# Reordering a mixer layer's second half: the sample's attention first, all of the prompts' outputs last

**Profiler page.** How to read it: one execution, slowest core, us unless ns; L and a number is a source line. 1 busy time by engine, 2 the same in 40 slices (tenths; PEclk the granted TensorE clock), 3 DMA queues, 4 the chain that set the end, 5 groups by cost and what they waited for, 6 DMA issues and landing times.

```text
span 306.4 us, 4981 instructions; the slowest of 8 cores (300.0 to 306.4 us)
## 1 busy us (share of the span) xinstructions
PE 222.8 (73%) x1591; PEld 115.5 (38%) x1613; DVE 168.1 (55%) x294; ACT 134.1 (44%) x221; POOL 88.9 (29%) x112
## 2 busy tenths in 40 slices
PE   0015113599998998999957998989988878689820
PEld 0003101266445453545523544344443534445400
DVE  0003305954386243739999587454882646747563
ACT  0053023653572264556822262715653936943411
POOL 8600000000000323434784362703741311530303
PEclk9998555599999999999995999978999899969995
DMA  6999999999950176300931831907807904302403
GB/s 154 205 167 158 214 233 153 145 194 225 163 161 0 14 125 99 75 36 34 167 41 37 126 116 44 157 8 213 129 3 104 165 7 139 139 2 70 187 22 137
DMA packets 27838, 35.00 MB, mean 114 GB/s; under 512 B 4831, under 2 KB 21410, under 8 KB 27812
## 3 DMA queue, kind: packets, MB, share of 16 engines
q0 software_dynamic: 20032, 17.33, 41.4%
q1 hardware_dynamic: 7780, 17.34, 18.0%
HBM read 46.22 MB, written 5.77 MB: 170 GB/s over the span
## 4 chain that ended last, share of the span: by engine, by line
PE 47%; DMA 20%; DVE 16%; issue 8%; ACT 4%; POOL 3%; DVEq 1%; SPq 0%; ACTq 0%; POOLq 0%
PE psb L519 45%; DMA arena<-wmod 8%; DMA arena<-xT 6%; DMA arena<-wout 6%; DVE arena L972 3%; PE psb L762 2%; DVE arena L1240 1%; DVE arena L1122 1%; POOL arena L1317 1%; DVE arena L1235 1%; DVE arena L1096 1%; DVE arena L1219 1%; DVE arena L1245 1%; ACT arena L940 1%; DVE arena L1135 1%
## 5 line engine op out<-in xcount | busy, mean ns | idle before, releaser
L519 PE MATMUL psb<-arena 128*128 128x512 bf16 (+9 forms) x1335 | 204.7, 308 | 66.8 <-ACT arena L802 31.4
L519 PEld LDWEIGHTS psb<-arena 128*128 128x128 bf16 (+3 forms) x1357 | 99.4, 101 | 165.9 <-issue 99.3
L940 ACT ACTIVATE arena<-psb 128x1024 bf16<-128x1024 f32 x32 | 32.3, 1031 | 15.2 <-PE psb L519 15.2
L1258 POOL DMA_DIRECT2D arena<-win x6 | 5.4, 910 | 93.9 <-PE psb L519 93.9
L762 PE MATMUL psb<-arena 128*128 128x129 bf16 x256 | 22.4, 238 | 4.9 <-ACT arena L940 2.7
L972 DVE TENSOR_TENSOR arena<-arena 128x512 f32<-128x512 f32 x24 | 14.7, 685 | 17.9 <-ACT arena L811 17.9
L762 PEld LDWEIGHTS psb<-arena 128*128 128x128 bf16 x256 | 16.7, 106 | 12.5 <-issue 12.5
L1307 POOL TENSOR_TENSOR arena<-arena 128x512 f32<-128x512 f32 x12 | 16.6, 1386 | 15.2 <-DVE arena L1096 15.2
L1291 POOL TENSOR_TENSOR arena<-arena 128x512 bf16<-128x512 f32 (+1 forms) x12 | 14.2, 1196 | 23.4 <-DVE arena L1082 23.4
L966 DVE TENSOR_TENSOR arena<-arena 128x1024 bf16<-128x1024 f32 x3 | 3.7, 1225 | 28.9 <-DMA arena<-xT 28.9
L866 ACT CAST arena<-psb 128x512 bf16<-128x512 f32 x12 | 7.1, 590 | 24.1 <-PE psb L519 24.1
(11 more groups left out here) (107 smaller groups left out, 227.2 us busy)
## 6 DMA issues: line engine op xcount, KB each, us to landing
arena<-win POOLq DMA_DIRECT2D x7, 1024.0 KB, 46.5
arena<-xT SPq DMA_DIRECT2D x6, 1024.0 KB, 13.4
arena<-wmod POOLq DMA_DIRECT2D x6, 1024.0 KB, 20.5
arena<-xtm SPq DMA_DIRECT2D x6, 512.0 KB, 3.3
arena<-wout POOLq DMA_DIRECT2D x2, 1024.0 KB, 14.5
yp<-arena SPq DMA_DIRECT2D x4, 512.0 KB, 3.0
ndk<-arena SPq DMA_DIRECT2D x4, 256.0 KB, 2.0
ndv<-arena SPq DMA_DIRECT2D x4, 256.0 KB, 2.4
```

The costliest lines, as they stand in the source:

```text
L519: return nc.tensor.matmul(out, lhsT=lhsT, rhs=rhs, start=start, stop=stop)
L940: a.activation(out=E[n % 4], in_=psb2(it), func=AF.Exp, scale=SCALE_ATT).then_inc(EV[it][0], 1)
```

**Timings so far.**

| | before |
|---|---|
| median of 3 runs | 307.44 us (306.67 to 308.97) |
| profiled execution, its own time | 307.41 us |
| its span on the slowest core, core 6 | 306.4 us |
| spans of the 8 cores | 300.0 to 306.4 us |
| mean granted TensorE clock by core | 0.891 to 0.959 |
| TensorE busy | 222.8 us (73%) |
| VectorE busy | 168.1 us (55%) |
| ScalarE busy | 134.1 us (44%) |
| GpSimd busy | 88.9 us (29%) |

**Reference program.**

```python
h = rmsnorm(x, norm_gain) * (1 + sc) + sh
gq, gk, gv, g_f, g_b, dq, dk, dv, gate = project(h, w_in, w_alpha, b_alpha)
o_gla = gla_bidirectional(gq, gk, gv, g_f, g_b, s0_f, s0_b)
# prompts: keys of the prompt itself (256); sample: 512 cached keys + 1024 own, rotary
a = softmax(q1 k1 / 8) - lam * softmax(q2 k2 / 8)
o_diff = a @ v
og = rmsnorm(o_gla, gla_gain)                   # per head
od = rmsnorm(o_diff, diff_gain) * (1 - lam_init)
o = concat([og, od]) * silu(gate)
x = x + gt * (o @ w_out)
y = rmsnorm(x, final_gain)
```

**Patch.** The sample's attention jobs come right after the values, with the key blocks rotated so that the cached keys are last; the six `G 1` products (sample tiles first), the gate modulation (`mr`, `gb`) fill its steps. The prompts' eight jobs follow it, with the sample's outputs among them. The prompts' outputs are last. `oq` is gone: an output product has all eight chunks at once. Six x rows are loaded into the place of the weight buffers after the last `mr`, and the product, scaled in a buffer `yt`, is added to them there.

```diff
-    jobs = [(ci, h, p) for ci in range(3) for h in range(4) for p in range(1 if ci < 2 else 6)]
+    jobs = [(ci, h, p) for ci in (2, 0, 1) for h in range(4) for p in range(1 if ci < 2 else 6)]
...
-    main += [[("G", 1, T)] for T in range(6)]
...
-    side += [steps[0], [("ot", 1, 0)], [("hs", 3, 0)], [("ga", 5)], [("hp", 2, 0)], steps[1], [("hp", 3, 0)], [("go", 2)], steps[2],
-             [("ot", 2, 0)], [("hs", 4, 0)], steps[3], [("ot", 3, 0)], [("hs", 5, 0)], steps[4], [("hp", 4, 0)], steps[5], [("hp", 5, 0)], steps[6],
-             [("ot", 4, 0)], steps[7], [("ot", 5, 0)], steps[8]]
...
-    o += spread(rest, ends)
-    o += [("op", 4), ("op", 5), ("hs", "s", 3), ("hp", "s", 3), ("ot", "s", 3)]
-    o += [("oq", 4), ("oq", 5), ("fs", 4), ("fs", 5), ("fn", 4), ("fn", 5)]
...
+    for n, it in enumerate([("G", 1, T) for T in (4, 5, 0, 1, 2, 3)] + [("mr", 4), ("mr", 5)] + [("gb", i, nb) for i in range(2) for nb in range(2)]):
+        steps[1 + 2 * n if n < 6 else 6 + n].append(it)
+    for h in range(4):
         n = 6 * h + 6
+        steps[n].append(("hs", "s", h))
+        steps[n + 1].append(("hp", "s", h))
+        steps[n + 3].append(("ot", "s", h))
+
+    steps[28] += [("op", 4)]
+    steps[29] += [("hs", 0, 1)]
+    steps[30] += [("op", 5), ("hs", 1, 1), ("fs", 4)]
+    steps[31] += [("hp", 0, 1), ("fs", 5)]
+    steps[32] += [("hp", 1, 1), ("ot", 0, 1), ("fn", 4)]
+    for st in steps:
+        o += st
+    o += [("hs", 2, 1), ("hs", 3, 1), ("ot", 1, 1), ("fn", 5), ("op", 0), ("hp", 2, 1), ("fs", 0), ("hp", 3, 1), ("op", 1), ("ot", 2, 1), ("ot", 3, 1),
+          ("fn", 0), ("fs", 1), ("op", 2), ("fn", 1), ("fs", 2), ("op", 3), ("fn", 2), ("fs", 3), ("fn", 3)]
...
-        t = again(z4, 16 * 1024)
-        xn = [t.take([128, D], F32) for _ in range(2)]
+        t = again(z4)
+        xn = [t.take([128, D], F32) for _ in range(6)]
...
-        xt = [t.take([128, D], F32) for _ in range(2)]
+        yt = [t.take([128, D], F32) for _ in range(2)]
...
+        def block_of(ci, p, i):
+
+            return 2 * p + i if ci < 2 else (2 * p + 4 + i) % 12
...
-                        P.wait_ge(sem("d_ck"), 64)
+                        if p >= 4:
+                            P.wait_ge(sem("d_ck"), 64)
...
-                        v.tensor_tensor(out=xn[T % 2][:, nb * 512:(nb + 1) * 512], in0=psb(("op", T), nb), in1=gt_bc[ii][:, nb * 512:(nb + 1) * 512],
+                        v.tensor_tensor(out=yt[n % 2][:, nb * 512:(nb + 1) * 512], in0=psb(("op", T), nb), in1=gt_bc[ii][:, nb * 512:(nb + 1) * 512],
...
-                    V.wait_ge(sem("d_xt%d" % (T % 2)), 16 * ((n + 1) // 2))
-                    v.tensor_tensor(out=xn[T % 2], in0=xn[T % 2], in1=xt[T % 2], op=ALU.add).then_inc(sem("yadd"), 1)
+                    V.wait_ge(sem("d_xt"), 16 * 6)
+                    v.tensor_tensor(out=xn[T], in0=xn[T], in1=yt[n % 2], op=ALU.add).then_inc(sem("yadd"), 1)
...
-                elif k == "op" and it[1] < 4:
-                    T = it[1]
-                    S_.wait_ge(sem("yadd"), ONO[T])
-                    q.dma_start(out=xt[T % 2], in_=xtm_d[(T + 2) * 128:(T + 3) * 128, :]).then_inc(sem("d_xt%d" % (T % 2)), 16)
+                elif it == max(last("mr"), last("G"), key=lambda it_: WHERE[it_]):
+
+                    S_.wait_ge(*MM[last("G")])
+                    S_.wait_ge(*MM[last("mr")])
+                    for T in (4, 5, 0, 1, 2, 3):
+                        q.dma_start(out=xn[T], in_=xtm_d[T * 128:(T + 1) * 128, :]).then_inc(sem("d_xt"), 16)
```

More of the change, by code:

```diff
@@ L135, in work_order @@
     main = [[("G", 0, T)] for T in range(6)] + [[("dv", T)] for T in (8, 0, 9, 1, 10, 2, 11, 3, 4, 5, 6, 7)]
-    main += [[("G", 1, T)] for T in range(6)]
-    def post(T, half):
-        return [[("hs", T, half)], [("hs", T + 1, half)], [("hp", T, half)], [("hp", T + 1, half)], [("ot", T, half)], [("ot", T + 1, half)]]
-    steps = attention_steps()
     side = [[it] for it in (("gc", 0), ("gd", 0), ("gc", 1), ("oA",), ("ga", 0), ("gA", 0), ("gc", 2), ("ga", 1), ("gc", 3), ("gd", 1), ("go", 0),
@@ L143, in work_order @@
                             ("ga", 2), ("gA", 1), ("hs", 0, 0), ("gc", 4), ("hs", 1, 0), ("ga", 3), ("hp", 0, 0), ("gc", 5), ("gd", 2), ("hp", 1, 0),
-                            ("go", 1), ("gA", 2), ("ot", 0, 0), ("ga", 4), ("hs", 2, 0))]
-    side += [steps[0], [("ot", 1, 0)], [("hs", 3, 0)], [("ga", 5)], [("hp", 2, 0)], steps[1], [("hp", 3, 0)], [("go", 2)], steps[2],
-             [("ot", 2, 0)], [("hs", 4, 0)], steps[3], [("ot", 3, 0)], [("hs", 5, 0)], steps[4], [("hp", 4, 0)], steps[5], [("hp", 5, 0)], steps[6],
-             [("ot", 4, 0)], steps[7], [("ot", 5, 0)], steps[8]]
[3 rows of a table added]
@@ L148, in work_order @@
     o += spread(main, side, 1)
[L151 to L156, removed]
-        n = 6 * h + 6
-        rest[n] = rest[n] + [("hs", "s", h)]
-        rest[n + 1] = rest[n + 1] + [("hp", "s", h)]
-        rest[n + 3] = rest[n + 3] + [("ot", "s", h)]
@@ L161, in work_order @@
-    o += spread(rest, ends)
-    o += [("op", 4), ("op", 5), ("hs", "s", 3), ("hp", "s", 3), ("ot", "s", 3)]
-    o += [("oq", 4), ("oq", 5), ("fs", 4), ("fs", 5), ("fn", 4), ("fn", 5)]
+    steps = attention_steps()
+    for n, it in enumerate([("G", 1, T) for T in (4, 5, 0, 1, 2, 3)] + [("mr", 4), ("mr", 5)] + [("gb", i, nb) for i in range(2) for nb in range(2)]):
+        steps[1 + 2 * n if n < 6 else 6 + n].append(it)
+    for h in range(4):
+        n = 6 * h + 6
+        steps[n].append(("hs", "s", h))
+        steps[n + 1].append(("hp", "s", h))
+        steps[n + 3].append(("ot", "s", h))
@@ L252, in last_read @@
                 return WHERE[("mt",)]
-            if k == "op" and it[1] >= 4:
-                return WHERE[("oq", it[1])]
             return WHERE[it]
@@ L293, in build_program @@
                 EV[it] = EV[("mt",)]
-            if k == "op" and it[1] >= 4:
-                EV[it] = EV[("oq", it[1])]
         MM = {it: (sem("mm_" + it[0]), NTH[it]) for it in ORDER if it[0] in NBANKS}
@@ L480, in build_program @@
         POSTS = [it[1:] for it in ORDER if it[0] == "hs"]
-        OPS = [it for it in ORDER if it[0] == "op" and it[1] < 4 or it[0] == "oq"]
+        OPS = [it for it in ORDER if it[0] == "op"]
         ONO = {it[1]: i + 1 for i, it in enumerate(OPS)}
@@ L736, in pe @@
                         P.wait_ge(sem("ropeadd"), 12)
-                        P.wait_ge(sem("d_ck"), 64)
+                        if p >= 4:
+                            P.wait_ge(sem("d_ck"), 64)
                     for i in range(2):
-                        kap, _ = kblock(ci, h, 2 * p + i)
+                        kap, _ = kblock(ci, h, block_of(ci, p, i))
                         for m in range(2):
@@ L746, in pe @@
                     _, ci, h, p = it
-                    nkb = 2 if ci < 2 else 12
+                    n_p = 1 if ci < 2 else 6
                     job = ("qk",) + it[1:]
@@ L750, in pe @@
                     P.wait_ge(sem("dv1s"), NTILE)
-                    if ci == 2:
+                    if ci == 2 and p >= 4:
                         P.wait_ge(sem("d_cv"), 64)
@@ L755, in pe @@
                     for i in range(2):
-                        kb = 2 * p + i
+                        kb = block_of(ci, p, i)
                         _, vap = kblock(ci, h, kb)
@@ L762, in pe @@
                                 ins = nc.tensor.matmul(psb(it, qb)[:, m * 129:(m + 1) * 129], lhsT=es_[:, m, i * 256 + qb * 128:i * 256 + (qb + 1) * 128], rhs=vap,
-                                                       start=(kb == 0 and m == 0), stop=(kb == nkb - 1 and m == 1), skip_group_check=True)
+                                                       start=(p == 0 and i == 0 and m == 0), stop=(p == n_p - 1 and i == 1 and m == 1), skip_group_check=True)
                     ins.then_inc(MM[it][0], 1)
@@ L770, in pe @@
                         P.wait_ge(*EV[("ot", T, 1)])
+                    else:
+                        P.wait_ge(*EV[("ot", "s", 3)])
                     for nb in range(2):
-                        for mc in range(8 if T < 4 else 7):
-                            if T >= 4 and mc >= 4:
-                                P.wait_ge(*EV[("ot", "s", mc - 4)])
+                        for mc in range(8):
                             o_ = oT0[T][:, mc, :] if mc < 4 else oT1[:, T, mc - 4, :]
                             ins = mm(psb(it, nb), o_, woutb[:, mc, nb * 512:(nb + 1) * 512], mc == 0, mc == 7)
-                        if T < 4:
-                            ins.then_inc(sem("op_done"), 1)
-                elif k == "oq":
-                    T = it[1]
-                    P.wait_ge(*EV[("ot", "s", 3)])
-                    for nb in range(2):
-                        mm(psb(("op", T), nb), oT1[:, T, 3, :], woutb[:, 7, nb * 512:(nb + 1) * 512], False, True).then_inc(sem("op_done"), 1)
+                        ins.then_inc(sem("op_done"), 1)
         def act():
@@ L948, in act @@
```

(24 more changed lines are left out.)

**Predicted.** No engine was taken to bound the kernel throughout where the change acts. Savings of 3 and 4 us, less 2 and 1 lost, with 0 for the preload, gave 4 us off: 303.5 us, range 297 to 310.

**Effect.** The kernel now needs 4.4% more time.

The changed kernel is slower: 320.33 us median of 4 runs (319.09 to 321.87) against 307.11 us (306.67 to 308.97), a ratio of 1.0435 with a 95% interval of 1.040 to 1.0471. Executions in which the cores of one die ran at a lower clock, some per cent slower, are left out of every median and ratio here.

What follows compares the result with a forecast made beforehand.

Steps and rivals of the forecast that it cites:

- The end: Behind the last product: one prompt row instead of two sample rows in step, 9 us instead of 12, 3 saved.
- VectorE gets eight attention epilogues (...), six rows (...) and four posts in the last 45 us (...): 1 lost.: Last 45 us: VectorE gets epilogues at about 1.5 us each, rows at 2 x 0.7 + 1.24 us, and posts; 1 us lost.
- fall inside filled work: 4 saved: Latency waits of the sample's posts and the early output-weight wait fall inside filled work; 4 us saved.
- the linear attention's rows lose their filling: In the linear attention's rows: the filling work moves away, 2 us lost.
- VectorE held the pace of the kernel before from 215 to 230 us: Kernel before, 215 to 230 us: VectorE holds the pace, busy 12.67 of 15 us with prompts' attention and linear attention's rows.
- the preload costs nothing: Preloaded x takes waits from the output rows but transfers beside the output weights: 0 us.
- The way to the other side: At the end: VectorE's prompt epilogues and all rows, about 42 us from the first prompt job, set the end; kernel takes 309 us.

**Why the prediction was wrong.**

The prediction was 303.5 us, in a range of 297 to 310; measured were 320.3 us. The main cause of the slowdown is that the prompts' attention-half rows and all output products stand behind the sample's attention, where little is left to fill the waits of a row's chain (square, reduce, root, scale, gate, transpose, product, add). What follows the sample's attention grew by 35.6 us for 22.6 us of TensorE's work: 13.0 us lost, where the two profiled spans are 12.4 us apart. With the prompts' attention-half rows and outputs put last alone, and x loaded so that TensorE never waited for the output weights, the kernel took 318.7 us, 10 of the 13 us, and TensorE waited 11.6 us for the prompts' gating products behind the attention; in the changed kernel it waits 9.4 us for them there, and in the kernel before 2.0 us in all from 150 us on.

- The end. The step was that one prompt row after the last product takes 9 us instead of 12. It held: 318.8 - 309.9 = 8.9 us, against 306.4 - 294.5 = 11.9, 3.0 us won.
- "VectorE gets eight attention epilogues (...), six rows (...) and four posts in the last 45 us (...): 1 lost." This is the step that failed. Behind the sample's last job 13.0 us were lost although the end won 3.0, so where it put 1 us, 16.0 us were lost: 12.1 us of TensorE idling ahead of the last product and 3.9 us of its products at the lower clock. The step looked at how much VectorE has to do and put it beside TensorE's work, as if they would overlap. They don't: a product waits for its own row's gating, and VectorE takes that up in its order, behind other rows. The stretch took 56.0 us with 33.6 us of TensorE's work and 42.7 us of VectorE's in it. What VectorE has to do is a part: without the six additions (7.4 us of its work) the kernel took 315.6 us and the waits for gating products were 6.4 instead of 9.4 us. But with the prompts' eight attention jobs moved back to their old place VectorE was busy only 28.8 of 41.5 us there, TensorE still waited 13.2 us for gating products, and the kernel took 327.9 us.
- The step that latency waits and the wait for the output weights "fall inside filled work: 4 saved". The mechanism was right: TensorE idled 58.0 - 47.8 = 10.2 us in the sample's attention before and 50.7 - 47.0 = 3.7 after, 6.5 less. But its work there fell by only 0.8 us where 4.6 us had left on balance, since the granted clock went from 0.91 to 0.84. So 2.7 us came of it. The prediction had no term for the clock; from 150 us on TensorE was busy 7.3 us longer with the same work, which is these 3.8 us and the 3.9 us above, less 0.4 won ahead of the sample's attention.
- The step that the linear attention's rows lose their filling, at 2 us: right in mechanism and size: 2.1 us were lost there, with 4.5 us of waits for those rows' gating products between 195 and 215 us. With the gate products put back there the waits were 3.7 us and the kernel took 322.5 us, so they could not have filled it alone.
- The reading that VectorE held the pace of the kernel before from 215 to 230 us, with 12.67 of 15 us busy: TensorE was busy for 13.07 there, so the row does not show it.
- The step that the preload costs nothing: right for the changed kernel, where TensorE has no wait for the output weights. By itself, in the old order, it took 318.8 us, because the weights needed 27.1 instead of 17.1 us beside 3 MB of x.
- The way to the other side, that VectorE with about 42 us sets the end at 309 us, named the right stretch and its work well (42.7 us), but priced it as work alone. VectorE idled 13.3 us in that stretch; the waits of a chain without filling were not in it.

What stays open: how the loss at the end divides between VectorE's amount of work and its order, beyond the part that went with the additions; no order with the sample's rows behind the prompts' gating was run. Nor was the changed order run with the outputs alone put back among the sample's steps.

**What to carry to other kernels.**

An end that is made only of chains (normalise, gate, transpose, multiply, add) can take longer than the work of any engine in it: here 56.0 us, with 42.7 us of work on the busiest. Keep a long stretch of independent work, such as attention jobs, to spread such chains over, and put last as few of them as can be. Before a move, price both ends: what the stretch that is left loses as filling, and what the place of arrival has left to fill. A preload that is free in one order can hold up a transfer that is near its use in another.

**What the runs showed of the hardware.**

In the same order of the work the output weights took 17.1 us with nothing from the other queue beside them, 19.6 us beside 1.05 MB of x, and 27.1 us beside 3.15 MB. The Trainium skill, in "DMA: Bandwidth & Descriptors", section "Queues, rings and completion order", says that each DMA engine takes turns, packet by packet, between the queues that have work for it. The three times agree with such sharing; the single turns stand in no view here.

TensorE's granted clock fell at several places after the change. Windows of two of them:

```profile
232.00:246.00 14.00, 13.67 (x108) 6.24 (x108) 5.53 (x11) 8.62 (x13) 5.62 (x6) 0.98 0.30 42
246.00:256.00 10.00, 10.00 (x55) 4.65 (x53) 1.36 (x3) 4.60 (x8) 0.00 (x0) 0.51 0.99 241
...
282.00:287.50 5.50, 0.00 (x0) 0.00 (x0) 4.94 (x9) 1.15 (x2) 2.51 (x4) 0.90 0.00 0
287.50:292.00 4.50, 2.02 (x11) 1.20 (x12) 4.06 (x6) 2.32 (x4) 1.14 (x3) 0.50 0.00 2
```

From 287.5 to 292 us it is at 1.2 GHz, after 5.5 us without work, so a wait for a gating product is paid a second time in the next products: behind the sample's attention the changed kernel's products took 3.9 us more than their work at the full clock. But from 246 to 256 us it is at 1.2 GHz too, and there TensorE had been busy for 13.67 of 14 us and stayed busy for all 10; what it had done were the gate modulation's products, two weight columns wide or two rows deep, among attention jobs. What made the clock fall there is not shown. The Trainium skill, in "TensorE: Matmul & The Clock Gate", section "What's actually happening", says that the clock follows how busy TensorE has been, throttled by default and released by activity. The first place agrees; at the second TensorE was busy and the clock low, and the measurement decides.
